# One PSUM bank moved from the index heads' products to the sums over heads

**Trace summary.** One profiled execution on the slowest core, in us unless ns is written; L12 is line 12 of the kernel. 1 busy time (PEld: TensorE's weight loads), 2 busy tenths in 40 slices (PEclk: granted clock), 3 DMA queues, 4 the chain that ended last, 5 costly groups with the idle time before them and its releaser, 6 DMA issues.

```text
span 1254.7 us, 20951 instructions; the slowest of 8 cores (1237.8 to 1254.7 us)
## 1 busy us (share of the span) xinstructions
PE 1029.6 (82%) x6395; PEld 513.0 (41%) x6395; DVE 571.3 (46%) x1452; ACT 523.0 (42%) x1141; POOL 201.0 (16%) x386
## 2 busy tenths in 40 slices
PE   0478899999999997555568997788888988667999
PEld 0345544444554444333434443233334444223443
DVE  0476656421335771211121222688688888711111
ACT  1377654323331003132123102788998997510000
POOL 1054442000000001111110004302212031120000
PEclk9998999999999998777778998999999999887999
DMA  9955259600535344646354310700000000058543
GB/s 209 243 160 168 74 95 170 116 1 1 85 66 92 62 68 85 103 86 114 68 102 84 68 35 5 131 1 1 2 1 1 2 1 2 1 98 197 135 136 109
DMA packets 26508, 99.65 MB, mean 79 GB/s; under 512 B 4856, under 2 KB 6912, under 8 KB 20512
## 3 DMA queue, kind: packets, MB, share of 16 engines
q0 software_dynamic: 9792, 59.05, 27.7%
q1 hardware_dynamic: 16608, 39.25, 10.4%
HBM read 146.53 MB, written 10.81 MB: 125 GB/s over the span
## 4 chain that ended last, share of the span: by engine, by line
PE 62%; DMA 14%; DVE 12%; issue 6%; ACT 5%; POOL 1%; DVEq 0%; SPq 0%; ACTq 0%; POOLq 0%
PE ps L777 18%; PE ps L740 10%; PE ps L1003 9%; DMA t<-cache_k,t 8%; DMA t<-xall 6%; DVE t L1386 4%; PE ps L925 4%; PE ps L950 3%; PE ps L717 3%; PE ps L838 2%; PE ps L861 2%; DVE t L1016 2%; PE ps L937 1%; ACT t L1606 1%; PE ps L975 1%
## 5 line engine op out<-in xcount | busy, mean ns | idle before, releaser
L777 PE MATMUL ps<-t,t 128*128 128x512 bf16 (+1 forms) x1920 | 310.9, 316 | 0.5 <-DVE t L1279 0.2
L777 PEld LDWEIGHTS ps<-t,t 128*128 128x128 bf16 x1920 | 140.3, 99 | 147.5 <-issue 12.6
L1606 ACT ACTIVATE t<-ps 128x512 bf16<-128x512 f32 (+1 forms) x320 | 159.8, 557 | 17.2 <-PE ps L950 12.4
L1386 DVE TENSOR_SCALAR_CACHE_REDUCE t<-t,t 128x512 bf16<-128x512 f32 (+7 forms) x112 | 158.2, 1413 | 14.5 <-DVE t L1391 0.9
L1003 PE MATMUL ps<-t,t 128*128 128x512 bf16 (+1 forms) x576 | 129.6, 388 | 11.5 <-DVE t L1415 11.5
L925 PE MATMUL ps<-t,t 128*128 128x512 bf16 (+1 forms) x320 | 114.6, 367 | 20.8 <-ACT t L1606 18.8
L740 PE MATMUL ps<-t,t 128*128 128x512 bf16 x576 | 130.0, 379 | 0.0
L950 PE MATMUL ps<-t,t 128*128 128x512 bf16 (+1 forms) x320 | 112.9, 371 | 7.7 <-POOL t L654 7.7
L1622 ACT ACTIVATE t<-ps 128x512 bf16<-128x512 f32 x144 | 86.1, 598 | 32.5 <-PE ps L977 27.7
L838 PE MATMUL ps<-t,t 128*128 128x128 bf16 x256 | 27.4, 292 | 81.1 <-DMA t<-cache_k,t 81.1
L1003 PEld LDWEIGHTS ps<-t,t 128*128 128x128 bf16 (+1 forms) x576 | 55.8, 98 | 85.2 <-issue 21.2
(11 more groups left out here) (195 smaller groups left out, 1384.6 us busy)
## 6 DMA issues: line engine op xcount, KB each, us to landing
t<-w_f POOLq DMA_DIRECT2D x20, 1024.0 KB, 11.2
t<-xall SPq DMA_DIRECT2D x17, 1024.0 KB, 6.6
t<-w_q POOLq DMA_DIRECT2D x4, 2048.0 KB, 22.9
t<-w_out POOLq DMA_DIRECT2D x4, 2048.0 KB, 22.4
t<-xall SPq DMA_DIRECT2D x32, 256.0 KB
y_own<-t SPq DMA_DIRECT2D x32, 256.0 KB
t<-w_kv POOLq DMA_DIRECT2D x4, 592.0 KB, 22.9
t<-norm_in SPq DMA_DIRECT2D x1, 1024.0 KB, 13.0
```

Source lines behind the costliest of these rows:

```text
L777: ins = pe.matmul(ps[bk][:, 0:nn], lhsT=Wf[l % NF][:, kt, sub * 128:(sub + 1) * 128], rhs=xnT_own[:, kt, c0:c0 + nn], start=kt == 0, stop= ...
L1386: chain(v.tensor_scalar(out=junk[:, 0:nk], in0=X, scalar1=bis[:, 6:7], scalar2=None, op0=ALU.is_ge, op1=ALU.add, accum_out=bis[:, 7:8]))
L1606: ac.activation(out=Rh[k % 6][:, 0:ncol], in_=ps[(0, 1, 7)[k % 3]][:, 0:ncol], func=AF.Relu).then_inc(s_rl, 1)
```

**Starting point.**

- median of 3 executions: 1256.39 us
- lowest, highest: 1254.36, 1357.98 us
- the profiled execution: 1256.24 us
- its span, slowest core (7): 1254.7 us
- spans of the 8 cores: 1237.8 to 1254.7 us
- TensorE busy, whole span: 1029.6 us (82%)
- ScalarE busy, whole span: 523.0 us (42%)
- VectorE busy, whole span: 571.3 us (46%)
- 850 to 1050 us, busy: TensorE, VectorE, ScalarE: 177.5, 164.3, 179.8 us of 200

**Task.**

```python
def index_scores(qi, wi, ki, q_pos, k_pos):
    dots = jnp.einsum("bthd,bld->bthl", qi.astype(jnp.float32), ki.astype(jnp.float32))
    s = jnp.einsum("bth,bthl->btl", wi.astype(jnp.float32), jax.nn.relu(dots))
    return jnp.where(k_pos[None, None, :] <= q_pos[None, :, None], s, -jnp.inf)
...
        sc = index_scores(qib, wib, ki, tb, k_pos)
        _, idx = lax.top_k(sc, topk)
        valid = idx <= tb[None, :, None]
        return sparse_attend(qb, take_rows(k, idx), take_rows(v, idx), valid)
```

**Change tried.** Head products alternate between banks 0 and 1, where they went round 0, 1 and 7, and a product waits for the Relu of two heads before it, where it waited for that of three before. The sums of the chunks alternate between banks 2 and 7, and a chunk's first sum waits for the copy of the chunk before the last one.

```diff
@@ TensorE, head_sum
-                if h == 0 and n > 0:
-                    pe.wait_ge(s_isev, n)
-                pe.matmul(ps[2][:, 0:ncol], lhsT=Dg[p % 2][:, h, :], rhs=Rh[k % 6][:, 0:ncol],
+                if h == 0 and n > 1:
+                    pe.wait_ge(s_isev, n - 1)
+                pe.matmul(ps[(2, 7)[n % 2]][:, 0:ncol], lhsT=Dg[p % 2][:, h, :], rhs=Rh[k % 6][:, 0:ncol],
                           start=h == 0, stop=h == 15 and not has_mask).then_inc(s_dgm, 1)
@@ TensorE, head step
-                    if k >= 3:
-                        pe.wait_ge(s_rl, k - 2)
-                    pe.matmul(ps[(0, 1, 7)[k % 3]][:, 0:ncol], lhsT=QIT[:, h // 2, TORD[p] * 128:(TORD[p] + 1) * 128],
+                    if k >= 2:
+                        pe.wait_ge(s_rl, k - 1)
+                    pe.matmul(ps[(0, 1)[k % 2]][:, 0:ncol], lhsT=QIT[:, h // 2, TORD[p] * 128:(TORD[p] + 1) * 128],
                               rhs=KIT[:, h % 2, k0:k0 + ncol], start=True, stop=True).then_inc(s_qk, 1)
                     if h >= 2:
                         head_sum(k - 2)
@@ TensorE, mask of a chunk
-                        pe.matmul(ps[2][:, lo:lo + 256], lhsT=ident_b, rhs=cmaskb[:, par * 256:(par + 1) * 256],
+                        pe.matmul(ps[(2, 7)[n % 2]][:, lo:lo + 256], lhsT=ident_b, rhs=cmaskb[:, par * 256:(par + 1) * 256],
@@ ScalarE, head step
-                    ac.activation(out=Rh[k % 6][:, 0:ncol], in_=ps[(0, 1, 7)[k % 3]][:, 0:ncol], func=AF.Relu).then_inc(s_rl, 1)
+                    ac.activation(out=Rh[k % 6][:, 0:ncol], in_=ps[(0, 1)[k % 2]][:, 0:ncol], func=AF.Relu).then_inc(s_rl, 1)
@@ ScalarE, chunk step
-                    ac.activation(out=IS[p % 2][:, k0:k0 + ncol], in_=ps[2][:, 0:ncol], func=AF.Copy).then_inc(s_isev, 1)
+                    ac.activation(out=IS[p % 2][:, k0:k0 + ncol], in_=ps[(2, 7)[n % 2]][:, 0:ncol], func=AF.Copy).then_inc(s_isev, 1)
```

**Effect.** The edit cost 0.66% of the run time.

| | before | after |
|---|---|---|
| median | 1256.18 us (6 executions) | 1264.88 us (6 executions) |
| ratio, 95% interval | | 1.0066, 1.0052 to 1.0079 |
| the profiled execution | 1256.24 us | 1265.75 us |
| its span, slowest core | 1254.7 us (core 7) | 1264.2 us (core 5) |
| attention on core 2, first head product's weight load to start of last search | 303.0 us | 312.9 us |

A forecast was written before the change was run, and what follows sets the result against it. From 813.74 to 1007.67 us TensorE and ScalarE by turns were taken to bound the kernel, then VectorE. The groups' 10.6 us, taken as 10, gave 1256.4 + 10 = 1266 us, 8 in 10 between 1257 and 1281.

The forecast's parts named there:

- The second sum bank removes no wait: At chunk changes: a new chunk's sum waits for its first Relu, which follows the old bank's copy; nothing removed.
- The loop of 1.27 us for two heads: Product to its Relu's end and back to TensorE: about 1.27 us, so two banks hold heads to 0.64 us each.
- One matmul lost per group of over two heads, 48 groups, 10.6 us: Heads between score slots, 813.74 to 1007.67 us: each group over two heads long loses about 0.22 us, 10.6 us in all.
- The 48 heads without slots are mostly covered: Two tiles of heads ahead of the slots: 48 x 0.14 = 7 us lost, mostly covered by VectorE's search.
- After tile 5's search begins, VectorE sets the end: After 1007.67 us: VectorE sets the end, and nothing changes.
- The lower bound from the 25 old waits, 5.5 us: Heads among slots: counting only TensorE's 25 waits of before, at 0.22 us each, the loss is 5.5 us.
- the rival of 31 us: Some 224 heads among slots each pay 0.14 us, 31 us, giving 1288 us; slower by over 2% had chance 0.14.

**Why the prediction was right, and where a term was off.**

The forecast was 1266 us, 10 us more than before, within 2%. Measured: 1264.88 us, 8.7 us more.

**The cause.** The kernel is slower because each head's product now waits for the Relu of two heads before instead of three, a wait that TensorE already had for the sum just behind it. So TensorE gives up the one matmul that it could put ahead of that wait. With this wait alone put into the kernel before, its three product banks kept, it took 1.0079 of its time (1.0059 to 1.0098), against 1.0066 (1.0052 to 1.0079) for the whole change. With one more matmul put between the Relu and the product, the ratio rose to 1.0184.

**The second sum bank removes no wait: right.** ScalarE copies the old chunk's sum ahead of the new chunk's first Relu, which the new sum needs too. With the sums left in one bank and the rest as changed the ratio was 1.0053 (1.0034 to 1.0073), and the attention of one core, from its first head to the last search of VectorE, took 312.9 us, as with two.

**The loop of 1.27 us for two heads: right.** It was added up from 0.38 matmul, 0.15 to ScalarE, 0.60 Relu and 0.14 back. After the change a row of heads shows products at 773.28 and, two heads on, 774.55 us, 1.27 apart. Before, they were 0.49 us a head, the pace at which ScalarE's Relus follow each other, though each is recorded for 0.60. The Trainium skill, Perfetto Trace Analysis, section "Per-instruction lifecycle", puts the recorded end of such an instruction at the acknowledgement of its write, and lets the next one begin to fetch sooner; this trace agrees in so far as 11 Relus fit into 5.60 us. The loop waits for the whole record and for the two hand-overs, where the pace does not: that is why two banks hold it to 0.64 us a head.

**One matmul lost per group of over two heads, 48 groups, 10.6 us: the size was off.** This is the term that was mis-sized, in two ways. A group is the heads between two slots (a slot is the attention over 128 keys for four query heads). First the count: among the slots of tile 2 the 64 heads of tile 4 go 3, 3, 2, so 16 groups and not 24 are over two heads long. That makes 8 groups of six, 16 of four and 16 of three, 40 in all, and 40 x 0.22 = 8.8 us. Groups of one and two lose next to nothing: the delay grew by 0.1 us over the whole stretch that has no others. Then the loss of one group. From tile 0's first slot to the copy of tile 2's last sum, with the same granted clock of 1.00, the changed kernel took 36.30 us, and the one with the tighter wait on the heads without slots alone 33.41. So the 8 groups of six cost 2.9 us on one core, 0.36 each and not 0.22. From one search to the next, the 16 of four cost 3.1 us against the kernel before (55.90 for 52.77), and the 16 of three 2.9 (58.04 for 55.14): 0.20 and 0.18 each. The three make 8.9 us. That a group of six loses more than one matmul fits the 0.15 us a head that the longer loop costs in a long row, but no run takes the heads of a group apart.

**The 48 heads without slots are mostly covered: right.** With two banks and the tighter wait on these alone the ratio was 1.0005 (0.9991 to 1.0019). The sum gave them 7 us. The first 16 delay the first search by 1.8 us, and the other 32 lose 3.9 us that TensorE would otherwise have waited for the first tile's mask. With that wait down from 4.82 to 0.93 us, TensorE also kept its full clock, where in the kernel before it had fallen to the lower level behind the wait; the stretch behind it took 0.7 us less (33.41 for 34.13), and 0.9 us of delay is left at the last search. The forecast did not reckon with that fall of the clock; that it is what gave the 0.7 us back is read from two traces and not shown by a run of its own.

**After tile 5's search begins, VectorE sets the end: right.** The delay on one core was 9.8 us at tile 4's search, and 9.9 at tile 5's and at the last.

**The lower bound from the 25 old waits, 5.5 us, was too low, and the rival of 31 us too high.** TensorE's waits for a Relu on one core went from 25 to 60 ahead of products and 9 ahead of sums. So not all of the 224 heads among slots pay, and not only those pay where TensorE had waited before. The waits for masks took up 4.1 of the 14.2 us by which those for Relus grew.

That the total came out so near is in part luck. The groups were counted too many (10.6 us for 8.8), those of six lost more than was reckoned, the 0.9 us of the first heads was counted as nothing, and the fall of the clock in the kernel before was left out. The attention grew by 9.2 to 10.0 us on each of the eight cores in the profiled executions, the medians by 8.7 us; by the interval of the ratio that is 6.5 to 9.9 us, and no run looks into the rest.

**What to carry to other kernels.**

Before a buffer is moved from one ring to another, look at the wait that each ring causes: is there another wait of the same instruction, or of one just behind it, that comes later anyway? A ring did not slow this kernel as long as the loop from write to release, divided by its depth, was under the pace of the slowest engine: with three banks 1.27 / 3 = 0.42 us against 0.49, with two 1.27 / 2 = 0.64. And where a product and a sum wait for the same event, let the one that feeds the other engine go first: with the sum first the ratio was 1.0184, with the product first 1.0066.

When TensorE gives up run-ahead, look also for idle time behind it that takes the loss up, and for what that idle time did to its clock: here a wait of 4.82 us in the kernel before went with a fall to the lower level, and where it was 0.93 us the stretch behind it took 0.7 us less.

**What the runs showed of the hardware that was not expected.**

The use of more banks is no gain of itself. The Trainium skill, Perfetto Trace Analysis, section "Matmul Optimizations", asks to use all 8 PSUM banks for the parallelism that they allow. This case bears that out only as far as the waits let it: the kernel before, the changed one and the one with only the wait tightened all use eight, at ratios 1, 1.0066 and 1.0079, and the one with bank 7 idle in the attention stands at 1.0053. What counted is how far the waits let TensorE run ahead.

At the lower of TensorE's two clocks (1.2 GHz; matmuls recorded at 0.63 us) the shallower ring left the pace as it was. The products were 0.86 us apart with three banks (775.89 to 776.75 us) and 0.85 with two (771.15 to 772.00 us): a head's two matmuls take longer than the loop, which by the sum above with 0.63 for the matmul is 1.52 / 2 = 0.76 us a head, an estimate. Only the start lost 0.41 us, where the third product waited for the first Relu.

The waits of TensorE for Relus lengthened without a lower granted clock: the medians of the two dies were 0.936 and 0.935 before and 0.941 and 0.937 after. On one core, between the first search and tile 2's, the clock was even higher after the change, 1.00 for 0.94: before, it fell in the idle 4.82 us ahead of the first slot, and these had shrunk to 0.70.
